# Side threads for the convolution branch, the head norms and the gate norm, staged outputs with earlier activation loads, and a reordered setup, in a two-layer streaming encoder step

## The edit

- The convolution with its layer norm, the second half of each head norm, and the gate's layer norm become threads of their own ("side" threads), spawned by the lane; flags tell the lane when their result is there. The head norm and the gate norm first copy the projection out of PSUM (with the gain multiplied in for the heads) and release the pair.
- Segments without PSUM are inserted before groups of ScalarE and VectorE work, and they no longer wait for the modelled PE time, so that work is appended in the order in which the model finds its inputs ready.
- At the end of layer 1, the result goes to a staging buffer and is stored from there. The last quarter of the next x is loaded into hT before the down projection starts, the other three quarters into xT as soon as each is read; a side thread computes the next tile's norm statistics there. The lane then copies the last quarter to xT.
- The model's costs for x loads, y stores, convolution copies and ScalarE's table switches are raised.
- Setup: x is loaded by GpSimd's queue, lane A's before and lane B's after the first three weight slots; identity, convolution weights, gate weights and the relative bias are prepared in another order, the bias only when the first feed-forward network begins.

```diff
 
+        TABLE = {AF.Exp: 0, AF.Ln: 0, AF.Silu: 1, AF.Sigmoid: 2}
+        state = {"table": None}
+
...
             rd = [in_] + [x for x in (scale, bias) if pt(x)]
-            return S.add("act", fn, rd, [out], 0.19 + nel(out) * 0.000833 + 0.09 * (len(rd) - 1))
+            cost = 0.19 + nel(out) * 0.000833 + 0.09 * (len(rd) - 1)
+            table = TABLE.get(func)
+            if table is not None and table != state["table"]:
+                state["table"] = table
+                cost += 1.28
+            return S.add("act", fn, rd, [out], cost)
 
         def dcost(ap, n=0):
...
+            L.yst = [f32v(u, 22528, 2, 512), f32v(u, 26624, 2, 512)]
+            L.x3 = hT[i].bitcast(F32)[:, 0:4, :].rearrange("p a b -> p (a b)").rearrange("p (a b) -> p a b", a=2)
+            L.sqx = [cat2[i][:, 0:2, :], cat2[i][:, 2:4, :], hT[i][:, 4:6, :], hT[i][:, 6:8, :]]
             L.stmp = f32v(u, 22528, 2, 512)
             L.sqU = bf16v(ub, 0, 8, 512)
             L.qT = bf16v(ub, 0, 4, 512)
             L.svn = bf16v(ub, 4096, 4, 512)
             L.s_sb = f32v(u, 8192, 2, 512)
-            L.rsn = f32v(u, 12288, 2, 512)
-            L.sqt = bf16v(ub, 16384, 2, 512)
+            L.rsn = [f32v(u, 12288, 2, 512), f32v(u, 24576, 2, 512)]
+            L.sqt = [bf16v(ub, 16384, 2, 512), bf16v(ub, 18432, 2, 512)]
             L.rden = f32v(u, 18432, 512)
+            L.svr = f32v(u, 20480, 4, 512)
+            L.qg = [f32v(u, 28672, 2, 512), f32v(u, 20480, 2, 512)]
             L.E = [[bf16v(ub, o + 2048 * j, 1024) for j in range(5)] for o in (20480, 4096)]
...
+        def spawn(gen):
+            th = Thread("side", gen)
+            threads.append(th)
+            th.step(None)
+
         def load_x(L, t, p):
-            dma("sp", L.xT[:, 2 * p:2 * p + 2, :], xp[t, :, 2 * p:2 * p + 2, :], "x%d_%d" % (L.i, p), us=2.5)
+            dma("sp", L.xT[:, 2 * p:2 * p + 2, :], xp[t, :, 2 * p:2 * p + 2, :], "x%d_%d" % (L.i, p), us=4.0)
...
-        def norm(L, gcol, sq):
-            b, _ = yield Seg([(sq[:, c, :], -0.2 * c) for c in range(8)], flag="pdone" if L.i == 1 else None)
+        def norm_stats(L, sq):
+            b, _ = yield Seg([(sq(c), -0.2 * c) for c in range(8)], flag="pdone" if L.i == 1 else None)
             for c in range(8):
-                mm(ps[:, b, 0:L.NT], o1024[:, :], sq[:, c, :], c == 0, c == 7)
+                mm(ps[:, b, 0:L.NT], o1024[:, :], sq(c), c == 0, c == 7)
             act(L.rs[:, :], ps[:, b, 0:L.NT], AF.Ln, bias=eps6[:, 0:1])
             act(L.rs[:, :], L.rs[:, :], AF.Exp, scale=-0.5)
             p_release(b)
+
+        def norm_apply(L, gcol):
+            yield Seg([L.rs[:, :], L.xT[:, :, :]], psum=False)
             for c in range(8):
                 stt(L.hT[:, c, :], L.rs[:, :], vecT[:, gcol + c:gcol + c + 1], L.xT[:, c, :], ALU.mult, ALU.mult)
+
+        def norm(L, gcol, sq):
+            yield from norm_stats(L, lambda c: sq[:, c, :])
+            yield from norm_apply(L, gcol)
+
+        def xnorm(L, t, first):
+            if not first:
+                yield Seg([L.x3], psum=False)
+                act(L.sqx[3], L.x3, AF.Square)
+            for p in range(4 if first else 3):
+                yield Seg([L.xT[:, 2 * p:2 * p + 2, :]], psum=False, flag=("xl", t, p))
+                act(L.sqx[p], L.xT[:, 2 * p:2 * p + 2, :], AF.Square)
+            yield from norm_stats(L, lambda c: L.sqx[c // 2][:, c % 2, :])
+            flags.add(("ns", t))
...
+            if layer == 1 and not L.smp and L.next is not None:
+                dma("sp", L.x3, xp[L.next, :, 6:8, :], "x%d_3" % L.i, us=4.0)
+                spawn(xnorm(L, L.next, False))
             for p in range(4):
                 b = None
                 for si, (k0, nk) in enumerate(((0, 8), (8, 7), (15, 7))):
                     b = yield from ws(L, lambda k: L.hid[:, k, :], list(range(k0, k0 + nk)), first=si == 0, last=si == 2, bank=b)
-                residual(L, b, p, sq)
                 if layer == 1 and not L.smp:
-                    c2 = slice(2 * p, 2 * p + 2)
-                    dma("sp", yp[L.t, :, c2, :], L.xT[:, c2, :], "y%d_%d" % (L.i, p), us=2.5)
-                    if p > 0 and L.next is not None:
-                        load_x(L, L.next, p - 1)
+                    x2 = L.xT[:, 2 * p:2 * p + 2, :]
+                    tt(L.yst[p % 2], ps[:, b:b + 2, :], x2, ALU.add)
+                    p_release(b)
+                    dma("sp", yp[L.t, :, 2 * p:2 * p + 2, :], L.yst[p % 2], "y%d_%d" % (L.i, p), us=3.5)
+                    if p < 3 and L.next is not None:
+                        load_x(L, L.next, p)
+                        flags.add(("xl", L.next, p))
+                else:
+                    residual(L, b, p, sq)
...
-                            "rep%d_%d" % (L.i, p), us=0.2)
+                            "rep%d_%d" % (L.i, p), us=2.5)
...
+            def conv_side():
+                yield from conv(0)
+                yield from conv(1)
+                yield from ln_conv(L, L.acv, L.xbf, L.sqc, L.aout, L.tmp)
+                flags.add(("aout", t))
+
             yield from glu(0)
             yield from glu(1)
-            yield from cslot()
-            yield from conv(0)
-            yield from hslot(0)
-            yield from bslot(0)
-            yield from conv(1)
-            yield from cslot()
-            yield from ln_conv(L, L.acv, L.xbf, L.sqc, L.aout, L.tmp)
-            yield from hslot(1)
-            yield from bslot(1)
+            spawn(conv_side())
+            for p in range(2):
+                yield from cslot()
+                yield from hslot(p)
+                yield from bslot(p)
             if last:
                 dma("sp", cap[:, :, :], tailA[:, :, 0:30], "outa")
                 dma("sp", cbp[:, :, :], nb[:, :, 0:2], "outb")
+            yield Seg(psum=False, flag=("aout", t))
             yield from outproj(L, lambda k: L.aout[:, k, :] if k < 4 else L.cat2[:, k - 4, :], L.hT)
...
-        def headnorm(L, b, g, out, rsn, sqt, kf=None):
+        def headnorm(L, b, g, out, qg, sqt, rsn, tag, kf=None, dst=None):
             NT = L.NT
             act(sqt, ps[:, b:b + 2, 0:NT], AF.Square)
-            b2, _ = yield Seg([sqt])
-            for i in range(2):
-                mm(ps[:, b2 + i, 0:NT], blk64[:, :], sqt[:, i, :], True, True)
-            act(rsn, ps[:, b2:b2 + 2, 0:NT], AF.Ln, bias=eps6[:, 0:1])
-            p_release(b2)
-            act(rsn, rsn, AF.Exp, scale=-0.5)
-            gv = vecT[:, VC[g]:VC[g] + 1]
-            if kf is None:
-                stt(out, ps[:, b:b + 2, 0:NT], gv, rsn, ALU.mult, ALU.mult)
-            else:
-                stt(kf, ps[:, b:b + 2, 0:NT], gv, rsn, ALU.mult, ALU.mult)
-                cp("dve", out, kf)
+            ts(qg, ps[:, b:b + 2, 0:NT], vecT[:, VC[g]:VC[g] + 1], None, ALU.mult)
             p_release(b)
+
+            def side():
+                b2, _ = yield Seg([sqt])
+                for i in range(2):
+                    mm(ps[:, b2 + i, 0:NT], blk64[:, :], sqt[:, i, :], True, True)
+                act(rsn, ps[:, b2:b2 + 2, 0:NT], AF.Ln, bias=eps6[:, 0:1])
+                p_release(b2)
+                act(rsn, rsn, AF.Exp, scale=-0.5)
+                yield Seg([rsn, qg], psum=False)
+                if kf is None:
+                    tt(out, qg, rsn, ALU.mult)
+                else:
+                    tt(kf, qg, rsn, ALU.mult)
+                    cp("dve", out, kf)
+                    if dst is not None:
+                        dma("sp", dst, kf, "outk", us=3)
+                flags.add(tag)
+            spawn(side())
...
             for h in range(2):
                 b = yield from as_seg()
-                bs.append(b)
+                act(L.svr[:, :, h * 256:h * 256 + 256], ps[:, b:b + 2, :].rearrange("p a b -> p (a b)").rearrange("p (a b) -> p a b", a=4),
+                    AF.Copy)
+                p_release(b)
+
+            def sv_side():
+                yield Seg([L.svr], psum=False)
                 for tb in range(4):
-                    src = ps[:, b + tb // 2, (tb % 2) * 256:(tb % 2) * 256 + 256]
-                    dst = st6[:, L.i, tb, 6 * h:6 * h + 6]
-                    S.add("dve", lambda e, src=src, dst=dst: e.bn_stats(out=dst, in_=src), [src], [dst], 0.45)
-            for tb in range(4):
-                src, dst = st6[:, L.i, tb, 0:12], mv[:, L.i, tb, :]
-                S.add("dve", lambda e, src=src, dst=dst: e.bn_aggr(out=dst, in_=src), [src], [dst], 0.18)
-            act(rsd[:, L.i, 0:4], mv[:, L.i, :, 1], AF.Ln, bias=eps5[:, 0:1])
-            act(rsd[:, L.i, 0:4], rsd[:, L.i, 0:4], AF.Exp, scale=-0.5)
-            for h in range(2):
+                    src, dst = L.svr[:, tb, :], st6[:, L.i, tb, 0:6]
+                    S.add("dve", lambda e, src=src, dst=dst: e.bn_stats(out=dst, in_=src), [src], [dst], 0.7)
                 for tb in range(4):
```

(144 more changed lines are left out.)

1 line of the change is left out of this document (removed).

## The computation

```python
def conv_mixers(h, ...):                       # layer 0
    a_val, a_gate, g_b, g_c, b_h = jnp.split(h @ w_in, 5, axis=-1)
    a = a_val * sigmoid(a_gate)
    a_out = silu(layernorm(causal_dwconv(a, prev_a, a_w) + a_b, g, b))   # width 31
    b_out = g_b * causal_dwconv(g_c * b_h, prev_b, b_w)                  # width 3
    return concat([a_out, b_out]) @ w_out

def layer1_mixer(h, ...):
    q, k, v, u, sv = jnp.split(h @ w_in, 5, axis=-1)
    q, k = rmsnorm_per_head(q), rmsnorm_per_head(k)       # 8 heads of 64
    att = softmax(q k^T / 8 + rel_bias, own 64-frame chunk and 8 chunks before) @ v
    gate = u * (tril(w_s) @ layernorm(sv) + b_s)          # chunks of 128 frames
    return concat([att, gate]) @ w_out

for layer in range(2):
    x += mixer[layer](rmsnorm(x))
    x += (silu(rmsnorm(x) @ w_gate) * (rmsnorm(x) @ w_up)) @ w_down
```

## Baseline

| | before |
|---|---|
| time, median of 3 runs | 3209.15 us (3206.59 to 3209.86) |
| profiled execution, time | 3208.8 us |
| its span (slowest core; all cores 3183.4 to 3207.2) | 3207.2 us |
| PE (TensorE matmul) busy | 3019.2 us, 94% |
| DVE (VectorE) busy | 935.4 us, 29% |
| ACT (ScalarE) busy | 852.4 us, 27% |
| mean granted TensorE clock, slowest core | 0.980 |
| PE on the chain that ended last | 78% |
| x load, issue to landing (median of 32, 512 KB) | 10.6 us |
| y store, issue to landing (median of 32, 512 KB) | 8.2 us |
| 65 KB copy for the convolution, issue to landing (median of 256) | 3.9 us |

### One profiled run, no edit

The page is one execution under the profiler, slowest core; times in us unless marked ns, Lnnn a source line. Parts: engine busy times, 40 slices in busy tenths (PEclk is TensorE's granted clock), DMA queues, the critical chain, the costliest instruction groups (busy, mean ns, idle before and its releaser), DMA issues.

```text
span 3207.2 us, 44895 instructions; the slowest of 8 cores (3183.4 to 3207.2 us)
## 1 busy us (share of the span) xinstructions
PE 3019.2 (94%) x18590; PEld 1442.8 (45%) x18590; DVE 935.4 (29%) x1290; ACT 852.4 (27%) x1009; POOL 214.7 (7%) x403
## 2 busy tenths in 40 slices
PE   4899988999889999999989999899997999989999
PEld 1344444544334444544434444454443444455444
DVE  4441142311136113331124411423112531152211
ACT  2331125511034111641013311264102421146210
POOL 1010000000000000000000000000000000000000
PEclk9899999999989999999989999999998999999999
DMA  8564432244753444224475444323456644532443
GB/s 138 99 92 73 67 60 48 41 73 76 158 117 61 81 71 70 44 43 79 80 163 102 71 78 74 60 47 53 78 101 154 90 73 76 80 66 44 73 75 82
DMA packets 96128, 257.62 MB, mean 80 GB/s; under 512 B 18281, under 2 KB 37105, under 8 KB 95930
## 3 DMA queue, kind: packets, MB, share of 16 engines
q0 software_dynamic: 59520, 198.99, 38.8%
q1 hardware_dynamic: 36410, 55.76, 6.6%
HBM read 417.45 MB, written 21.28 MB: 137 GB/s over the span
## 4 chain that ended last, share of the span: by engine, by line
PE 78%; DVE 6%; SPq 5%; DMA 3%; ACT 3%; issue 3%; DVEq 0%; POOL 0%; ACTq 0%; POOLq 0%
PE ps L420 78%; SPq L425 5%; DVE hT L395 3%; DMA yp<-xT 2%; ACT U L383 2%; DVE U L395 1%; DMA U<-U 1%; DVE U L391 1%; ACT rs L383 1%; ACT L383 1%; DVE hT L391 0%; DMA xT<-xp 0%; DMA U<-rb 0%; DVE U L402 0%; DVE xT L391 0%
## 5 line engine op out<-in xcount | busy, mean ns | idle before, releaser
L420 PE MATMUL ps<-hT,ring 128*128 128x512 bf16 x7936 | 1763.6, 382 | 30.9 <-ACT U L383 20.1
L420 PEld LDWEIGHTS ps<-hT,ring 128*128 128x128 bf16 x7936 | 774.3, 98 | 977.7 <-issue 77.7
L383 ACT ACTIVATE U<-ps 128x1024 f32<-128x1024 f32 (+2 forms) x430 | 405.7, 994 | 1131.5 <-PE ps L420 1102.2
L420 PE MATMUL ps<-U,ring 128*128 128x512 bf16 x3072 | 675.9, 379 | 0.0
L391 DVE TENSOR_TENSOR U<-ps,U 128x1024 bf16<-128x1024 f32 x208 | 254.6, 1224 | 1027.1 <-PE ps L420 1011.5
L420 PEld LDWEIGHTS ps<-U,ring 128*128 128x128 bf16 x3072 | 298.5, 98 | 356.4
L425 POOL DMA_DIRECT2D ring<-w x384 | 203.4, 530 | 2894.8 <-PE ps L420 2880.6
L391 DVE TENSOR_TENSOR xT<-ps,xT 128x1024 f32<-128x1024 f32 x128 | 155.8, 1223 | 513.0 <-PE ps L420 513.0
L383 ACT ACTIVATE hT<-xT 128x1024 bf16<-128x1024 f32 x96 | 100.7, 1055 | 629.5 <-DVE xT L391 335.1
L395 DVE SCALAR_TENSOR_TENSOR hT<-rs,vecT,xT 128x512 bf16<-128x512 f32 x256 | 172.2, 746 | 162.5 <-ACT rs L383 162.5
L420 PE MATMUL ps<-ring,hT 128*128 128x256 bf16 x1024 | 120.3, 274 | 7.0 <-DVE hT L395 3.5
(11 more groups left out here) (117 smaller groups left out, 1035.5 us busy)
## 6 DMA issues: line engine op xcount, KB each, us to landing
ring<-w POOLq DMA_DIRECT2D x320, 512.0 KB, 6.0
ring<-w POOLq DMA_DIRECT2D x64, 448.0 KB, 5.2
U<-U SPq DMA_DIRECT2D x256, 65.0 KB, 3.9
xT<-xp SPq DMA_DIRECT2D x32, 512.0 KB, 10.6
yp<-xT SPq DMA_DIRECT2D x32, 512.0 KB, 8.2
ext_b<-ext_a SPq DMA_DIRECT2D x1, 2048.0 KB
kp<-U SPq DMA_DIRECT2D x2, 512.0 KB, 4.2
vp<-U SPq DMA_DIRECT2D x2, 512.0 KB, 7.2
```

The costliest lines, as they stand in the source:

```text
L383: return e.activation(out=out, in_=in_, func=func, **kw)
L420: return S.add("pe", lambda e: e.matmul(out, lhsT, rhs, start=start, stop=stop), [lhsT, rhs], [out], c)
```

## On the chip

Faster: a run takes 1.0% less time than it did.

Compared in executions whose two dies (groups of four cores) ran alike, which leaves out two of its four, the changed kernel takes 0.9899 of the time before (95% interval 0.9861 to 0.9937): 0.9899 x 3209 = 3177 us, 32 us less. Its two executions took 3183.22 and 3169.24 us. In what follows a time given for a run is its ratio times the 3209 us of the kernel before.

What follows compares the result with a forecast made beforehand. Bound by TensorE, busy 3019.2 of 3207.2 us, so only parts of 188 us idle could go, apart from the clock. Waits 98 us plus clock 12, less 6 misplaced, net 104: 3209 - 104 = 3105 us, range 3060 to 3165.

Steps and rivals of the forecast that it cites:

- the term for the convolution: Convolution's copies, waited for once for 16.4 us: in a side thread other slots fill that wait, saving 13 us.
- waits the model misplaces: Whole kernel: 6 us set against the gains for waits that the scheduler's model puts in the wrong place.
- The prediction's warning: Every projection: new order fits real durations worse, holes reopen, 8 us per pass, 128 us, ending at 3233; slower 0.05.
- Tile change: Squares of newly loaded x, 48.2 us in 12 waits: earlier last-quarter load and statistics save 40 us.
- PSUM held by norms: Waits for ScalarE's work in U, 32.6 us in 25 waits, partly PSUM pairs held by norms: 15 us saved.
- Start: Before the first weight matmul at 51.22 us: mask off lane A's way, matmul begins near 22 us, 22 us saved.
- Clock: Whole kernel: mean clock of 0.980 hides some 60 us; fewer holes give 12 us of it back.

## Afterwards

### Why the prediction had the sign right and the size wrong

Forecast was 3105 us, a gain of 104 us; the gain was 32 us (ratio 0.9899, 0.9861 to 0.9937). **The main cause of the shortfall: the convolution, moved to a thread of its own, was placed by a scheduler that believes its 16 copies are issued in 0.1 us each, while SyncE takes 0.63 us.** With this one number set to 0.65 the kernel took 0.9736 of the time before, 3124 us, 52 us less than the changed kernel. The step that failed is the term for the convolution, "with the convolution in a side thread other slots fill that: 13 us", and with it the 6 us set aside "for waits the model misplaces": the thread's misplaced convolution alone cost 52 us. The prediction's warning that the new order might fit the real durations worse named the right mechanism, but it looked for it in ScalarE's work, and the forecast gave it 6 us.

- **Convolution: forecast 13 us saved; in truth the largest loss.** Before, TensorE waited once for the copies, 16.4 us. After, it waited 13 times, 44.8 us, and the convolution's 1024 matmuls took 75.9 us in place of 60.1: 28 + 16 = 44 us worse. I took "other slots fill that" from the idea of a side thread and never asked how long the copies take from the first issue to the last landing (14.3 us in the changed kernel's trace; the model has 6.1). Before, the lane's order kept at least one weight slot between the copies and their use, and nearly all copies but the first were in time in spite of the wrong number. Nor was the 16.4 us wait one that the thread could be credited with: with everything else of the change kept and the convolution put back into the lane's order it was gone as well (no core waited more than 0.6 us). By the traces it belonged to a 2 MB transfer in HBM beside which the first copies ran (see the relative bias below). That run took 21 us less than the changed kernel, not 44, since waits for weight slots (12.0 to 25.7 us) and for gated products (4.0 to 15.8 us) grew.
- **Tile change: forecast 40 us, about right.** With result staging, earlier x loads and early statistics undone, everything else kept, the kernel took 1.0011 of the time before: they are worth 36 us, with 28 us more of waits for squares and normalized activations. Without them the change as it stood would have been no gain at all.
- **PSUM held by norms: forecast 15 us.** Waits for ScalarE's work in the scratch buffer fell from 32.6 to 16.2 us on the slowest core. That agrees, though no run isolated it.
- **Start: forecast 22 us, got 3.** The first weight matmul moved from 51.2 to 48.2 us. I read the 22.4 us wait for GpSimd's mask as the mask being queued behind the weight loads, and took the reordering for its cure. The mask's own row on GpSimd's timeline names a small load, not the weight loads: in the kernel before SyncE needed 19.2 us to issue the convolution's taps behind x, so the gate's weights and bias were issued only at 26.4 to 28.7 us and the relative bias table, the last of them, at 29.2 us. In the new order the gate's were issued at 6 to 7 us and the mask still waited until 38 us. Issued first, the taps landed in 1.9 us in place of 31.0, the mask was done at 11.5 us and the first weight matmul began at 24.5 us, where I had forecast 22. The time did not fall by that alone (0.9906, 0.9887 to 0.9926); about 10 us were left at the next tile change in the median core.
- **Not foreseen: the relative bias prepared later.** Its 2 MB transfer was issued at 44.6 us before and at 197.7 us after. Before, the first copies ran beside it (21.2 us to landing, against 2.1 us later) and TensorE waited 16.4 us for them; now weight loads run beside it and TensorE waits 12.0 us once for a weight slot. So the hole was moved rather than closed: from 180 to 260 us TensorE was busy for 79.0 us before and for 63.4 us after. That GpSimd stood still behind that transfer was my explanation; giving the transfer 50 us in the model moved its dependents away but left a wait of 9.2 us and the time as it was (0.9907). What remains is that the weight load itself took 17 us there against a median of 5.4. Loads were slow beside the transfer in both its places, but no run moved it alone.
- **Clock: forecast 12 us back.** The mean granted clock of the slowest core rose from 0.980 to 0.986 and reached 0.993 when the copies were modelled rightly. TensorE's busy time fell by 3 us in the changed kernel and by 22.5 us (3019.2 to 2996.7) in that run. So the 12 us were not reached, because the new holes took them back; without most of these holes the term came out larger than forecast.

With the true issue time, the small loads first and the longer bias transfer in the model, the kernel took 0.9668 (0.9652 to 0.9684) of the time before: 3103 us, the forecast's 3105 us. That it meets the forecast's number is luck, since the terms behind that number were not those that came true. Of the 74 us between 3177 and 3103 us, 52 belong to the copies. The other 22 us belong to the small loads and the longer transfer together: the intervals of the two ratios overlap slightly (0.9675 to 0.9797 and 0.9652 to 0.9684), but the fourth convolution after the first tile change starts at 892 us in place of 916 in the median core. About 13 of these 24 us were there at the start already; which of the two alterations brought the rest was not isolated.

### What to carry to other kernels

Freeing work from a fixed order hands it to whatever decides the new order; check that model's durations against the trace for exactly the operations that become free, the issue time of a burst of small transfers above all. Before counting a wait as removed, follow the waiting engine's own row to what released it: an engine named by a wait can itself be waiting for a load. Small loads that a chain hangs on are issued ahead of the large ones. A large transfer that is moved takes its cost along: look at what runs beside it in the new place.

### What the runs showed of the hardware

A small load has no precedence over a large backlog. In the changed kernel the small loads issued on SyncE's queue at 1.1 to 5 us, while GpSimd queued x and weights, landed after 1.9 us (36 KB), 3.3 us (64 KB), 12.7 us (60 KB), 21.4 us (4 KB), 30.9 us (62 KB) and 31.0 us (64 KB), in the order of issue; with the last one issued first it took 1.9 us. In the first 60 us the packets of SyncE's queue took 4.6% of the 16 engines' time and those of GpSimd's queue 62%, so it was hardly their own size that held them up. The Trainium skill, "DMA: Bandwidth & Descriptors", section "Queues, rings and completion order", says that each engine takes turns between the queue rows, a whole packet at a time. From that one might expect a 64 KB load to slip through; the trace shows 31 us, so taking turns protected it little here.

Loads beside one large transfer inside HBM took several times as long. The 2 MB transfer took about 46 us in the changed kernel (issued at 197.7 us, waited for until 243.9 us); the weight load issued in that time, at 214.9 us, landed after 20.0 us, against a median of 5.4 us. In the kernel before, the 65 KB copies issued from 60 to 70 us, 15 to 25 us after the transfer, landed after 21.2 us, against 2.1 us for those issued from 96 to 110 us.

A short idle stretch can cost more than its length. The changed kernel's stretches around the convolution at 958.28 us, with columns as in the tables of stretches (length; busy PE, PEld, DVE, ACT, POOL; granted clock; DMA share; GB/s):

```profile
954.00:958.00 4.00, 0.02 (x1) 0.00 (x0) 0.00 (x0) 0.00 (x0) 0.00 (x0) 0.82 0.75 169
958.00:962.00 4.00, 3.72 (x36) 1.60 (x40) 0.77 (x2) 3.69 (x5) 0.00 (x0) 0.50 0.00 0
962.00:966.00 4.00, 4.00 (x40) 1.70 (x33) 0.00 (x0) 4.00 (x6) 0.00 (x0) 0.82 0.02 4
966.00:970.00 4.00, 4.00 (x21) 1.76 (x19) 1.73 (x3) 1.91 (x4) 0.53 (x1) 1.00 0.00 0
```

After 4.26 us without a matmul the clock stood at 0.50, that is 1.2 of 2.4 GHz, for the next 4 us, and came back after that: the 64 matmuls took 6.16 in place of 3.67 us, so the hole of 4.3 us cost 6.8 us. Not each hole did: after the one of 1.66 us at 115.0 us the same 64 matmuls took 3.67 us. The Trainium skill, "TensorE: Matmul & The Clock Gate", section "Part 1: The HAM clock gate", has half rate as the state of an engine at rest, which activity lifts; the trace agrees. The copies' 13 holes cost 44.8 us of waiting and 75.9 - 60.1 = 15.8 us of slower matmuls over those of the kernel before.
